# Ln and Exp of the mixer's norms moved into down projections, with a reload of Silu's table, and two blocks of h made by Pool alone

### Which function is being tuned?

```python
def rmsnorm(x, g):
    y = x * lax.rsqrt(jnp.mean(x * x, axis=-1, keepdims=True) + EPS)
    return y * g

def swiglu(h, w1, w3, w2):
    return (jax.nn.silu(h @ w1) * (h @ w3)) @ w2

def block(x, mods, ...):            # D_MODEL 1024, D_FF 2816
    h = rmsnorm(x, norm_ffn1) * (1.0 + m(1)) + m(0)
    x = x + 0.5 * m(2) * swiglu(h, w1_ffn1, w3_ffn1, w2_ffn1)
    h = rmsnorm(x, norm_mix) * (1.0 + m(4)) + m(3)      # the norm of this change
    mix, s_f, s_b = mixer(h, w_in, ...)
    x = x + m(5) * mix
    h = rmsnorm(x, norm_ffn2) * (1.0 + m(7)) + m(6)
    x = x + 0.5 * m(8) * swiglu(h, w1_ffn2, w3_ffn2, w2_ffn2)
    return x, s_f, s_b
```

### What was edited?

Ln and Exp leave `stats` and become a slice of their own, `root`. In the first SwiGLU's last group the slices are issued by `PLAN`, one number for every up and every chunk of a down: for block 1 `stats` comes behind the first up of block 3 and `root` behind the first chunk of block 2's down, with a one-element Silu ("w") behind the second chunk; block 1's `app` slices all come behind the last four ups; for block 2 `stats` comes behind the last up, `root` behind the first chunk of block 3's down, four `app` slices behind its last four chunks, and the other four in `phase_a`. Block 3's slices follow there. For blocks 2 and 3 Pool makes h of all eight chunks. The second SwiGLU and the other norms keep their numbers of ticks (`FREE`), with one slice more per norm.

```diff
@@ -342,11 +342,12 @@
             def stats(k0, n):
                 for kc in range(k0, k0 + n):
                     mm(ps[:, 7, :], onesB[:], bf(SQ + kc * KB, 512), kc == 0, kc == 7, [t_ones, st["sq"][kc]], [t_ps[7]])
-                if k0 + n == 8:
-                    r = f32(RSTD + sl * 2 * KB, 512)
-                    st["r"] = P.alloc("rstd%d" % sl, RSTD + sl * 2 * KB, 2 * KB)
-                    act(r, ps[:, 7, :], AF.Ln, [t_ps[7]], [st["r"]], scale=1.0 / D, bias=EPS)
-                    act(r, r, AF.Exp, [st["r"]], [st["r"]], scale=-0.5)
+
+            def root():
+                r = f32(RSTD + sl * 2 * KB, 512)
+                st["r"] = P.alloc("rstd%d" % sl, RSTD + sl * 2 * KB, 2 * KB)
+                act(r, ps[:, 7, :], AF.Ln, [t_ps[7]], [st["r"]], scale=1.0 / D, bias=EPS)
+                act(r, r, AF.Exp, [st["r"]], [st["r"]], scale=-0.5)
 
             def app(kc):
                 apply(kc, f32(RSTD + sl * 2 * KB, 512), st["r"])
@@ -354,13 +355,13 @@
             out = []
             if done is None:
                 out += [(lambda k0=k0: squares(k0, 2)) for k0 in (0, 2, 4, 6)]
-                out += [lambda: stats(0, 4), lambda: stats(4, 4)]
+                out += [lambda: stats(0, 4), lambda: (stats(4, 4), root())]
             else:
-                out += [lambda: stats(0, 8)]
+                out += [lambda: stats(0, 8), root]
             out += [(lambda kc=kc: app(kc)) for kc in range(8)]
             return out
 
-        def mod_apply(blk, gm_col, t_gm, sh_mod):
+        def mod_apply(blk, gm_col, t_gm, sh_mod, pool_only=False):
             def f(kc, r, t_r):
                 i = nrm["t"] % 4
                 nrm["t"] += 1
@@ -370,7 +371,7 @@
                 gm = der[:, gm_col + kc:gm_col + kc + 1]
                 sh = modT[:, sh_mod * 8 + kc:sh_mod * 8 + kc + 1]
                 rd = [t_t, t_gm, t_mod[sh_mod * 4 + kc // 2]]
-                if kc % 2 == 1:
+                if pool_only or kc % 2 == 1:
                     ts("pool", hv(kc, blk), tv, gm, sh, ALU.mult, ALU.add, rd, [t_h[kc][blk]])
                 else:
                     act(hv(kc, blk), tv, AF.Identity, rd, [t_h[kc][blk]], scale=gm, bias=sh)
@@ -650,24 +651,35 @@
 
         LAST = [("u", 0, 0, 6), ("u", 1, 0, 6), ("d", 0), ("u", 2, 0, 6), ("d", 1), ("u", 3, 0, 2), ("d", 2), ("u", 3, 2, 6), ("d", 3)]
 
-        def ffn_last(F, order, after_down, steps, nb=2):
-
-            for e in steps:
+        PLAN = [[0] * 6, [0] * 6, [0] * 8, [2] * 6, [0] * 8, [1, 0], [1, "w", 0, 0, 0, 0, 0, 0], [2, 2, 2, 3],
+                [1, 0, 0, 0, 1, 1, 1, 1]]
+        FREE = [[2] * (e[3] - e[2]) if e[0] == "u" else [1] * 8 for e in LAST]
+
+        def ffn_last(F, order, after_down, steps, plan, nb=2):
+
+
+            def behind(n):
+                if n == "w":
+                    act(warm[:], vcol(CC, 1), AF.Silu, [t_vec], [t_warm])
+                else:
+                    tick(n)
+
+            for e, ticks in zip(steps, plan):
                 blk = order[e[1]]
                 if e[0] == "u":
-                    for f in range(16 + e[2], 16 + e[3]):
+                    for f, n in zip(range(16 + e[2], 16 + e[3]), ticks):
                         F.up(f, blk, f - 16)
-                        tick(2)
+                        behind(n)
                 else:
                     sq = {}
                     for d in range(8):
                         F.down(16, 6, d, blk, nb)
                         square(sq, blk, d)
-                        tick(1)
+                        behind(ticks[d])
                     after_down(e[1], blk, sq)
 
         def norm3(blk, sq):
-            return norm_slices(blk, mod_apply(blk, GMM, t_dr["GMM"], 3), sq)
+            return norm_slices(blk, mod_apply(blk, GMM, t_dr["GMM"], 3, blk >= 2), sq)
 
         def after1(i, blk, sq):
             if i < 2:
@@ -681,7 +693,7 @@
 
         for i in range(4):
             wqkA.append(load_at("wqk%d" % i, O_WQK + i * 2 * KB, 2 * KB, wqk_d[i], 1024))
-        ffn_last(F1, range(NB), after1, LAST, 3)
+        ffn_last(F1, range(NB), after1, LAST, PLAN, 3)
 
 
         O_KT = [0, 8 * KB]
@@ -1227,7 +1239,7 @@
                     tick(1)
             return [stats] + [(lambda d=d: app(d)) for d in range(8)]
 
-        ffn_last(F2, ORD, after2, LAST[:-1], 3)
+        ffn_last(F2, ORD, after2, LAST[:-1], FREE, 3)
         for d in range(8):
             src = t_x[d][ORD[3]]
             for hf in range(2):
```

### Where does the old version spend its time?

How to read it: one execution, slowest core, us unless ns; L and a number is a source line. 1 busy time by engine, 2 the same in 40 slices (tenths; PEclk the granted TensorE clock), 3 DMA queues, 4 the chain that set the end, 5 groups by cost and what they waited for, 6 DMA issues and landing times.

```text
span 1312.1 us, 19003 instructions; the slowest of 8 cores (1306.9 to 1312.1 us)
## 1 busy us (share of the span) xinstructions
PE 1254.4 (96%) x6648; PEld 573.6 (44%) x6648; DVE 522.8 (40%) x808; ACT 397.3 (30%) x646; POOL 175.8 (13%) x298
## 2 busy tenths in 40 slices
PE   3789999999999999989999999999999999999996
PEld 0344444444444444344444444444444444444444
DVE  3233134211342344566467767521243122432456
ACT  5244100111001245677535345521100111001344
POOL 3112000100001011111335222300001000000000
PEclk9799999999999999999999999999999999999999
DMA  9993645546716210010412331903303111020223
GB/s 206 169 222 60 102 64 96 85 72 110 120 34 101 70 65 8 1 33 5 93 25 50 89 97 35 154 5 60 57 14 65 33 33 32 1 49 0 65 65 129
DMA packets 35084, 91.05 MB, mean 69 GB/s; under 512 B 4016, under 2 KB 10672, under 8 KB 32816
## 3 DMA queue, kind: packets, MB, share of 16 engines
q0 software_dynamic: 22464, 66.30, 29.8%
q1 hardware_dynamic: 12528, 23.54, 5.3%
HBM read 137.24 MB, written 14.68 MB: 116 GB/s over the span
## 4 chain that ended last, share of the span: by engine, by line
PE 85%; DMA 7%; DVE 3%; issue 2%; ACT 2%; POOL 1%; DVEq 0%; ACTq 0%; POOLq 0%
PE ps L236 85%; DMA sb_arena<-w_ada 7%; DVE sb_arena L264 2%; ACT sb_arena L249 1%; DVE sb_arena L253 1%; POOL sb_arena L233 1%; ACT L249 0%; PE ps L240 0%; POOL sb_arena L253 0%; DVEq L141 0%; POOL sb_arena L258 0%; DVE sb_arena L260 0%; POOL sb_arena L260 0%; DVE sb_modT L253 0%; ACTq L141 0%
## 5 line engine op out<-in xcount | busy, mean ns | idle before, releaser
L236 PE MATMUL ps<-sb_arena 128*128 128x512 bf16 (+4 forms) x5840 | 1201.1, 366 | 21.8 <-ACT sb_arena L249 10.2
L236 PEld LDWEIGHTS ps<-sb_arena 128*128 128x128 bf16 (+2 forms) x5840 | 537.0, 98 | 673.2 <-issue 67.0
L249 ACT ACTIVATE sb_arena<-ps 128x512 f32<-128x512 f32 (+3 forms) x281 | 166.2, 599 | 700.1 <-PE ps L236 697.5
L253 DVE TENSOR_TENSOR sb_arena<-sb_arena,ps 128x512 bf16<-128x512 f32 (+1 forms) x208 | 142.9, 687 | 466.8 <-PE ps L236 420.5
L264 DVE SCALAR_TENSOR_TENSOR sb_arena<-ps,sb_der,sb_arena 128x512 f32<-128x512 f32 (+1 forms) x200 | 145.1, 728 | 152.1 <-PE ps L236 152.1
L249 ACT ACTIVATE sb_arena<-sb_arena 128x512 bf16<-128x512 f32 (+4 forms) x193 | 123.3, 659 | 73.6 <-DVE sb_arena L264 62.9
L233 POOL DMA_DIRECT2D sb_arena<-w_ffn x88 | 47.0, 543 | 429.9 <-PE ps L236 381.9
L253 DVE TENSOR_TENSOR sb_arena<-sb_arena 128x512 f32<-128x512 f32 (+1 forms) x98 | 65.7, 713 | 47.3 <-ACT sb_arena L249 47.3
L260 POOL TENSOR_SCALAR sb_arena<-sb_arena,sb_der,sb_modT 128x512 bf16<-128x512 f32 x40 | 35.6, 892 | 249.9 <-DVE sb_arena L253 227.6
L264 DVE SCALAR_TENSOR_TENSOR sb_arena<-sb_arena,sb_vec 128x512 f32<-128x512 f32 (+1 forms) x72 | 53.2, 757 | 24.2 <-ACT sb_arena L249 15.0
L249 ACT ACTIVATE sb_arena<-sb_arena,sb_modT,sb_der 128x512 bf16<-128x512 f32 x48 | 38.6, 812 | 65.5 <-DVE sb_arena L253 41.8
(11 more groups left out here) (41 smaller groups left out, 162.8 us busy)
## 6 DMA issues: line engine op xcount, KB each, us to landing
sb_arena<-w_ffn POOLq DMA_DIRECT2D x44, 512.0 KB, 8.0
sb_arena<-w_ada POOLq DMA_DIRECT2D x36, 512.0 KB, 9.0
sb_arena<-w_ffn POOLq DMA_DIRECT2D x44, 256.0 KB, 9.7
y<-sb_arena SPq DMA_DIRECT2D x24, 256.0 KB, 3.0
sb_arena<-x POOLq DMA_DIRECT2D x4, 1024.0 KB, 11.8
sb_arena<-x SPq DMA_DIRECT2D x4, 1024.0 KB, 15.5
xspill<-sb_arena SPq DMA_DIRECT2D x4, 1024.0 KB, 4.0
sb_arena<-xspill SPq DMA_DIRECT2D x4, 1024.0 KB, 6.8
```

Source lines behind the costliest of these rows:

```text
L236: return P.add("pe", lambda e: e.matmul(out, lhsT, rhs, start=start, stop=stop), reads=flat(reads), writes=flat(writes))
L249: return P.add("act", lambda e: e.activation(out=out, in_=in_, func=func, **kw), reads=flat(reads), writes=flat(writes))
L253: return P.add(eng, lambda e: e.tensor_tensor(out=out, in0=in0, in1=in1, op=op), reads=flat(reads), writes=flat(writes))
```

### What were the times without the change?

| | before |
|---|---|
| time, median of 3 runs | 1315.23 us |
| profiled execution | 1313.73 us |
| its span (core 7, the slowest) | 1312.1 us |
| spans of the 8 cores | 1306.9 to 1312.1 us |
| PE busy | 1254.4 us (96%) |
| DVE, ACT, Pool busy | 522.8, 397.3, 175.8 us |
| table loads on ACT | 26, 33.4 us in all, 1283 ns each |

### What did the forecast say?

The prediction took PE to bound the kernel where the change acts, and summed 1315.2 - 8.2 (stops) - 0.7 (slower matmuls behind them) + 0.8 (given back) to about 1307.1 us, range 1304.8 to 1310.5.

### Faster or slower?

The kernel now needs 0.75% less time.

The kernel with the change took 1304.32 us (median of 4 runs, 1303.74 to 1304.99); its ratio to the kernel before is 0.9925, 95% interval 0.9912 to 0.9937, so 8.3 to 11.6 us less; the two medians differ by 10.9 us. All times are medians of the fast executions of a kernel; single slow ones, of 1362.55, 1425.24 and 1464.71 us, are left out.

The account below looks back on a forecast made before the run.

Parts of the forecast that it names:

- That the stops would go: PE between about 460 and 600 us: all three stops (1.84, 2.78, 3.58 us) were expected to go, 8.2 us.
- What comes back behind a stop: Matmuls on PE behind a stop, 229 ns each against 217 ns undisturbed: about 0.7 us more may come back.
- What is given back: About 0.8 us set against the gain: remains of the stops, and the second SwiGLU's norms, one slice more, ending later.
- Why the stops were there: Norm slices queued ahead of PE's needs: table loads delaying Silu at 504 and 530, ACT's block 3 h chunk at 567.
- The way to slower that was feared: Block 3's down: Pool's chunks far over 892 ns, PE stopping at every chunk, about 1319 us; chance of slower 0.03.

### Why was the prediction right in kind and short in size?

**Main cause.** PE stopped three times between 460 and 600 us, for 1.84, 2.78 and 3.58 us on every core, and behind the two longer stops it ran at half clock, about 3 us long, on six of the eight cores each. With the change these stops are gone, a new one of 0.31 us has come, and the clock stays at its higher level: the section fell from 138.6 us (one stretch at half clock) or 140.1 us (two) to 128.3 us on every core. On the slowest core 0.6 us were given back behind this section, 0.4 us in the second SwiGLU and 0.2 us in the mixer, so its span fell by 10.3 - 0.6 = 9.7 us. The median, 1304.32 us, lies 0.5 us below the forecast range of 1304.8 to 1310.5 us; by the ratio, 0.9925 of 1315.23, the time is 1305.4 us, inside it.

**That the stops would go: right.** The prediction counted 8.2 us of stops and allowed for a small rest; all three went, and with the new one of 0.31 us that is 7.9 us.

**What comes back behind a stop: the term that was mis-sized.** The prediction took 0.7 us, by holding the mean of 59 matmuls behind one stop against that of 144 undisturbed ones. The measured term is 2.4 us on the slowest core and 3.7 to 4.0 us on the four cores with two stretches at half clock; of the 2.4, 0.6 lie behind the first stop (2.44 us lost there in all, 1.84 as the stop) and most of the rest in one stretch of half clock. The mean hid it: among the 59 were eight narrow matmuls of the mixer (32 columns each) that take far less time than the others, so 229 ns on average stood for a stretch in which the granted clock was 0.50; 46 matmuls behind the first stop, which ran late behind DVE at full clock, weren't counted; and the third stop, behind which the profiled core kept its full clock, cost six other cores a half clock. With 8.2 - 0.3 + 2.4 - 0.6 the sum is 9.7 us.

**What is given back: about right.** 0.8 us were set against the gain; 0.3 us of a stop and 0.6 us behind the section were measured. Of the 0.6, 0.4 have the cause that was forecast, the norms of the second SwiGLU that have one slice more and end one tick later: the end of that SwiGLU took 47.80 us instead of 47.40, with a wait of 0.24 us in the last down, and 47.40 again where Ln and Exp were put back into the slice of the sum of squares. One run stands across: with Pool's chunks alone and no slice more it took 47.75 us, with a longer wait in another place; why is open. The other 0.2 us are two waits of PE for DVE in the mixer, 0.44 us each instead of 0.33, which only the run with Pool's chunks alone had as well; their cause is open too.

**Why the stops were there: half right.** The prediction said that each stop is a slice of a norm ahead of what PE needs; for the first two it named the table loads between the up projections, and slices of h only for the third. The third was as told. The first needed two things, loads among the ups and slices of h behind them, and taking either away is enough; the second needed ACT's chunks of h behind its loads. With Ln, Exp and both loads back between the ups and everything else as in the change, the section took the same 128.31 us and the kernel 1303.0 us. With block 1's h back in block 2's down, ACT still making half of it, and the loads out of the way, the section took 128.32 us and the kernel 1303.16 us. With the kernel before and only Pool's chunks, the loads still in place, the second stop was gone as well as the third, and the kernel took 1306.23 us. And in the kernel with the change ACT still makes chunks of block 1's h between the last ups, each after a wait of over 2 us, but without loads there, and PE doesn't stop. Whether block 2's own chunks on ACT would do as little harm there without the loads was not tried.

A late Silu alone costs PE nothing here, for PE has 3.45 us of matmuls per up and three banks to write to in a down. The Silu behind the loads started 3.8 us behind the start of the sum of squares with no load among the ups, 5.9 us with both loads, and 7.60 us in the kernel before, where a chunk of h stood between the two loads. Where slices of h came behind it, this lag did not shrink: ACT and DVE take their instructions in order, a chunk on ACT waits for its product on DVE, that one stands behind the product that waits for Silu, and the next Silu or the next addition stands behind both, so the lag was handed on from up to up into the down. The Trainium skill says so of the queues in "TensorE: Matmul & The Clock Gate", section on the array's architectural detail: "ACT/DVE are strict FIFO". The trace before agrees: copies that PE waited for 3.58 us stood behind a chunk at which ACT waited 2.36 us.

**The two parts of the change overlap.** Pool's chunks alone gave 8.7 us (1306.23 against 1314.88 timed beside it), the new order of slices alone 10.0 us (1304.89 against the same), both together 9.9 by the ratio; whole times can't tell the last two apart, the sections can (128.99 and 128.31 us). Pool's part removes the second and third stop by taking ACT out of the chain; the order removes the first by parting block 1's h from the loads, the second by taking block 2's norm out of the last ups, and the third by making block 3's norm later. The stop of 0.31 us came with this order: PE wants the bank that holds block 3's sum of squares, whose Ln now stands on ACT behind four activations of the mixer (0.98 us without Pool's part, where a chunk of h stands ahead of these too). Ln and Exp in the down and the reload of Silu's table were worth nothing beside the new places of the h slices: without them, the section was equal within 0.02 us and the end of the second SwiGLU 0.4 us shorter.

**The way to slower that was feared didn't come.** Pool did get slower, 970 ns a chunk on average instead of 892, and where block 3's down passes into the mixer, five chunks of block 2 in a row took 6.53 us, 1.31 us each (the timeline of Pool after, core 7):

```profile
...
537.40 6.53 POOL L260 TENSOR_SCALAR sb_arena<-sb_arena,sb_der,sb_modT 128x512 bf16<-128x512 f32 x5 [0.83 <-PE ps L236]
...
```

One product on DVE waited 0.58 us for a temporary buffer, but PE was not held up by it. The mean does not go by the number of chunks: with the new order alone Pool made 40 at 980 ns, with Pool's chunks alone 48 at 916 ns. Why these five took longer than the 0.77 us of others was not tried.

**The cost of a load.** A load took 1283 ns; one of them began as the square in front of it ended, and Ln began 1.30 us behind the load's start (527.32 to 528.62). The Trainium skill has the 1283 ns in "ScalarE: Activation LUTs", section "What ACT_TABLE_LOAD costs", and adds a drain that makes a switch 2.66 us; in this trace no such gap stands beside the load, and the measurement decides.

### What carries over to other kernels?

Before moving a costly instruction out of a stage, follow the queue behind it: the lag of two table loads on ACT, about 2 us, was harmless alone; with slices of h, which wait for another engine, between and behind the loads it was 3.8 us, did not shrink, and became a stop of 1.8 to 2.8 us, so moving those slices was worth as much as moving the loads. Price a stop by its length and by the matmuls behind it on every core, not on the profiled one alone, since the half clock that follows can add about 1.5 us (the section of 140.1 us beside that of 138.6). Compare a stage between two fixed marks on PE: here that repeated to 0.03 us over the cores where whole runs differ by more than 1 us.

### What did the runs show of the hardware that was not expected?

The same stop leaves the clock alone on one core and halves it on another: behind 2.78 us six of eight cores fell to a granted clock of 0.50, two stayed at 1.00, and behind 3.58 us again six fell, but not the same six (cores 0, 1, 3, 4, 6, 7 and cores 0 to 5). Behind 1.84 us none fell, in the kernel before and with Pool's chunks alone. What decides between the two was not tried. The half clock can also come late: behind the 3.58 us stop about the first us of matmuls still ran at 1.00 on all six cores.
